# Two DRAM tensors instead of one for the transposed input of a hybrid attention and RG-LRU layer

## The chip, the cores and the metric

The kernel runs on the 8 cores of one Trainium2 chip, the same program on each, with its own stream of the batch and its own inputs. The metric is the device time in microseconds of the slowest core. The kernel before took 874.03 us as the median of 3 runs (871.01, 874.03, 874.98). The profiled execution is a fourth run, of 870.35 us.

## The reference

One layer of a streaming encoder, for one prompt of 2048 frames and two running samples of 32 frames on each core:

```python
z = jnp.einsum('btd,de->bte', x, w_in) + b_in
q, k, v, g_attn, x_lru, g_lru = jnp.split(z, SPLIT_POINTS, axis=-1)
o_attn = _attn_prompt(q, k, v, sinks)            # 128-frame window, 16 query heads on 4 key heads
xc = conv_b + sum(conv_in[:, j:j + T] * conv_w[j] for j in range(CONV_WIDTH))
h = _rglru(xc, h0, w_ga, b_ga, w_gx, b_gx, lam)
u = jnp.concatenate([o_attn * jax.nn.silu(g_attn), h * jax.nn.silu(g_lru)], axis=-1)
y = _layer_norm(DEEPNORM_ALPHA * x + jnp.einsum('bte,ed->btd', u, w_out), ln_g, ln_b)
```

The input projection contracts over the 2048 features of x, so TensorE wants x with the features on the partitions: that is the transposed x that the change is about. The output adds x itself, which is read in its own layout from another tensor (`xp`).

## The kernel before, in words

The 2048 prompt frames are worked in two passes of 1024; the second pass carries the 64 sample frames too, so it has 1088 columns. Each pass has a projection stage (34 blocks of 128 output features, 16 slices of 128 contraction rows each, with the value tiles, attention and recurrence woven in between by a hand-written list of steps) and an output projection (`y_part`, L680), in 512-column groups that VectorE adds to x and normalises.

The transposed x of one pass lives in the SBUF tile `xT`, 128 partitions x 16 slices x 1088 columns in bf16. Every slice `xT[:, k, :]` is filled by one DMA that GpSimd issues (`xload`, L1219) and that turns float32 into bf16 on its way. In DRAM the tensor `xt` is `[16, 128, 2112]` in float32: a slice is 128 rows of 2112 numbers (8448 bytes), of which pass 0 wants the first 1024 (4096 bytes) and pass 1 the last 1088 (4352 bytes).

The opening of pass 0 is another form of projection (`ko`, L531): the first four blocks are computed together, slice by slice. GpSimd issues, for each k, the load of the four blocks' weights of slice k (`w4`, L1222, 256 KB in DRAM, 128 KB in SBUF) and the load of x slice k (512 KB in DRAM, 256 KB in SBUF), both counted on the semaphore `xT_in[k]`. TensorE waits for both and then issues 8 matmuls. Behind these 32 DMAs, in the same queue, stand the weights of the next blocks (`wload`, L1215, 1 MB each in DRAM), the gate weights and the value weights (L1233, L1240). Later on, L1252 loads the lower half of the output weights: `woB[:, q, :]` from `woutb_d[:, q * 2048:(q + 1) * 2048]`, that is 128 rows of 8192 bytes that lie 65,536 bytes apart in DRAM.

Pass 1's 16 x slices are issued at the end of pass 0's list in `prog_pool`, after the waits for the end of pass 0's projections and for the two normalisation tables (`ln_in`); TensorE is in pass 0's output projection then, and reads them first at the start of pass 1's projections, block 0 (L548, the wait for 48 in `ip_half`).

Of the kernel before, what the change touches and what calls it, by code (L numbers as in the profile page):

```python
# [14 lines left out]
D = 2048  # L15
SEQ = 2048
NPP = 1024
NS = 32
NCOL = NPP + 2 * NS
# [282 lines left out]
def build():  # L302
    nc = bass.Bass("TRN2", target_bir_lowering=False, dynamic_dma_scratch_size=4096)

    def din(name, shape):
        return nc.dram_tensor(name, shape, F32, kind="ExternalInput").ap()
# [1 line left out]
    def dout(name, shape):  # L308
        return nc.dram_tensor(name, shape, F32, kind="ExternalOutput").ap()

    xt_d = din("xt", [16, 128, SEQ + 2 * NS]); xp = din("xp", [SEQ, D]); xs = din("xs", [2 * NS, D])
    ck = din("ck", [2, 128, 256]); cv = din("cv", [2, 128, 256])
    w4_d = din("w4", [16, 128, 128 * KOUT]); cst_d = din("cst", [128, 170])
    win = din("win", [NBLK, 128, 2048]); wv_d = din("wv", [128, 4096]); wouta_d = din("wouta", [4, 128, 4096]); woutb_d = din("woutb", [128, 16384])
# [14 lines left out]
    def sb(name, shape, dt, at=None):  # L329
        size = int(np.prod(shape[1:])) * (2 if dt == BF16 else 4)  # L330
        size = (size + 31) // 32 * 32
        if at is None:
            at = place["at"]
            place["at"] = at + size
        return nc.alloc_sbuf_tensor_at("s_" + name, shape, dt, offset=at)
# [3 lines left out]
    xT = sb("xT", [128, 16, NCOL], BF16)  # L339
# [86 lines left out]
    xT_in = [Sig(nc, "xT%d_loaded" % k) for k in range(16)]  # L426
# [77 lines left out]
    def wtile(p, i):  # L504
        s = PL.slot[(p, i)]
        return wb[:, s, :] if s < 3 else wx[:, s - 3, :]
# [703 lines left out]
    def prog_pool(e):  # L1210
        def wload(p, i):
            before = PL.before[(p, i)]
            if before is not None:
                e.wait_ge(ip_done.sem, PL.ip[(before[0], WBLK[before[1]], len(GROUPS[before[0]]) - 1)])
            w_in_s[PL.slot[(p, i)]].on(e.dma_start(out=wtile(p, i), in_=win[i]), 16)  # L1215

        def xload(p, k):
            n = NPP if p == 0 else NCOL
            xT_in[k].on(e.dma_start(out=xT[:, k, 0:n], in_=xt_d[k, :, p * NPP:p * NPP + n]), 16)  # L1219

        for k in range(16):
            xT_in[k].on(e.dma_start(out=w4[:, k, :], in_=w4_d[k]), 16)  # L1222
            xload(0, k)
        for p in range(2):
            if p == 0:
                for i in (4, 5, 6):
                    wload(0, i)
            else:
                wload(1, 3)
                wload(1, 4)  # L1230
                for s, n in zip(y_out, STORES):
                    e.wait_ge(s.sem, 16 * n)
            wg_in.on(e.dma_start(out=wg[:].rearrange("p a c e -> p (a c e)"), in_=wg_d), 16)  # L1233
            if p == 0:
                wload(0, 7)
                c_idb.on(e.dma_start(out=identb[:], in_=ident_d), 16)
                wload(0, 8)
            else:
                wload(1, 5)
            wv_in.on(e.dma_start(out=wv[:].rearrange("p k n -> p (k n)"), in_=wv_d), 16)  # L1240
            if p == 1:
                for s in range(2):
                    ck_in.on(e.dma_start(out=ckst[:, s, :], in_=ck[s]), 16)
                    cv_in.on(e.dma_start(out=Vc[:, s, :, 0:64], in_=cv[s].rearrange("t (h d) -> t h d", h=4)), 16)
            nxt = 9 if p == 0 else 6
            for st in STEPS[p]:
                if st[0] == "ev" and st[2] == len(GROUPS[p]) - 1:
                    while nxt < NBLK and (PL.before[(p, nxt)][0] < p or PL.before[(p, nxt)][1] <= WBLK.index(st[1])):
                        wload(p, nxt)
                        nxt += 1  # L1250
                        for q in WOB_AT.get((p, nxt), ()):
                            woB_in.on(e.dma_start(out=woB[:, q, :], in_=woutb_d[:, q * 2048:(q + 1) * 2048]), 16)  # L1252
            assert nxt == NBLK
            e.wait_ge(lr_d.sem, NLD * (8 * p + 7) + 1)
            for cg in range(4):
                if cg == 1:
                    e.wait_ge(lr_d.sem, NLD * 8 * (p + 1))
                if cg == 3:
                    e.wait_ge(gt_d.sem, PL.gate_end[p])
                woA_in[cg].on(e.dma_start(out=woA[:, cg, :, :].rearrange("p k n -> p (k n)"), in_=wouta_d[cg]), 16)  # L1260
            if p == 0:
                for i in range(3):
                    wload(1, i)
                e.wait_ge(v_mm.sem, PL.vn[(0, 7)])
                e.wait_ge(ip_done.sem, PL.ip_end[0])
                e.wait_ge(ln_in.sem, 32)
                for k in range(16):
                    xload(1, k)
# [239 lines left out]
```

## Time and profile before

| | before |
|---|---|
| median of 3 runs | 874.03 us (871.01 to 874.98) |
| the profiled execution | 870.35 us |
| its span, slowest core | 869.3 us (the cores: 861.9 to 869.3) |
| TensorE busy | 826.1 us, 95% |
| VectorE, ScalarE, GpSimd busy | 66%, 56%, 8% |
| GpSimd's DMA queue | 60.33 MB in 19,728 packets |
| the x slices, pass 0 | 16 DMAs of 256 KB in SBUF, 17.9 us median to landing |
| the x slices, pass 1 | 16 DMAs of 272 KB in SBUF, 28.4 us median to landing |

TensorE is busy for 95% of the span, so the time is TensorE's work plus the few places in which it stands. "To landing" is counted from the issue, so it holds the time that a DMA stood behind earlier ones in its queue; what a DMA costs in a full queue is the distance between two landings. The sizes that the profile gives are those on the SBUF side, in bf16; on the DRAM side it is twice as much.

### The profile page before, as it was taken

What the parts mean: (1) busy time and instruction counts of PE and PEld (TensorE: products, weight loads), DVE (VectorE), ACT (ScalarE), POOL (GpSimd) and SP (SyncE); (2) the same over time, 40 slices, a digit from 0 to 9 for tenths busy, and PEclk for the clock granted to TensorE, in tenths of its full rate; (3) what the DMA queues carried; (4) which work ended last, traced back from release to release, by engine and by line L of the source; (5) the groups of instructions that cost most, each with busy time, mean ns of one, the idle gap of its engine ahead of it and who ended that gap; (6) DMA issues with size and microseconds to landing.
All of it is one profiled execution on the core that took longest, in us unless ns stands there. A gap on an engine that the chain in (4) does not pass through costs nothing.

```text
span 869.3 us, 15093 instructions; the slowest of 8 cores (861.9 to 869.3 us)
## 1 busy us (share of the span) xinstructions
PE 826.1 (95%) x4732; PEld 433.2 (50%) x4732; DVE 571.8 (66%) x1280; ACT 486.9 (56%) x1100; POOL 73.3 (8%) x141
## 2 busy tenths in 40 slices
PE   5779999999999999899999999999999999999994
PEld 1235644444444444344566765656565665344442
DVE  2024598989889811665732559989899996048654
ACT  0055299997978801121246368989898985022211
POOL 9002000000000010300020000000000000000000
PEclk9999999999999999899999999999999999999997
DMA  9999799878678599998598327667767647896422
GB/s 125 158 194 169 124 115 135 130 108 104 104 111 111 96 164 233 240 215 215 194 180 141 50 48 119 108 99 113 109 108 98 106 82 125 161 333 236 178 97 73
DMA packets 99206, 121.93 MB, mean 140 GB/s; under 512 B 75116, under 2 KB 78700, under 8 KB 93240
## 3 DMA queue, kind: packets, MB, share of 16 engines
q0 software_dynamic: 19728, 60.33, 46.3%
q1 hardware_dynamic: 79400, 60.64, 29.0%
q8 instruction: 39, 0.64, 0.3%
q14 instruction: 39, 0.32, 0.1%
HBM read 145.71 MB, written 18.14 MB: 188 GB/s over the span
## 4 chain that ended last, share of the span: by engine, by line
PE 75%; DMA 12%; DVE 4%; issue 3%; ACT 3%; POOL 2%; SPq 0%; DVEq 0%; ACTq 0%; POOLq 0%
PE p_PS L548 51%; PE p_PS L680 13%; DMA s_woA<-wouta 5%; DMA s_lnb<-lnb 4%; DMA s_xT<-xt 3%; PE p_PS L561 3%; PE p_PS L670 3%; PE p_PS L636 2%; PE p_PS L603 2%; DVE s_yy L1170 1%; POOL s_w L1222 1%; POOL s_xT L1219 1%; DVE s_yy L1186 1%; ACT s_junk L905 1%; DVE s_xc L978 0%
## 5 line engine op out<-in xcount | busy, mean ns | idle before, releaser
L548 PE MATMUL p_PS<-s_xT,s_wb 128*128 128x512 bf16 (+2 forms) x2528 | 461.9, 339 | 1.0 <-DMA s_wb<-win 1.0
L548 PEld LDWEIGHTS p_PS<-s_xT,s_wb 128*128 128x128 bf16 x2528 | 242.8, 98 | 190.7 <-issue 8.7
L905 ACT ACTIVATE s_junk<-s_yy,s_lnst 128x2048 bf16<-128x2048 f32 (+1 forms) x17 | 33.2, 1952 | 206.6 <-DVE s_lnst L1201 206.6
L680 PE MATMUL p_PS<-s_woB,s_uT 128*128 128x512 bf16 x512 | 120.5, 383 | 5.7 <-DVE s_yy L1186 4.3
L680 PE MATMUL p_PS<-s_woA,s_uT 128*128 128x512 bf16 x512 | 121.9, 386 | 3.3 <-DMA s_woA<-wouta 3.3
L874 ACT ACTIVATE s_Pe<-s_ssc,s_negm 128x193 bf16<-128x193 f32 (+3 forms) x272 | 118.6, 447 | 3.1 <-DVE s_negm L1050 2.0
L1186 DVE SCALAR_TENSOR_TENSOR s_yy<-s_yy,p_PS 128x512 f32<-128x512 f32 x66 | 43.3, 683 | 91.1 <-DMA s_yy<-xp 68.9
L680 PEld LDWEIGHTS p_PS<-s_woA,s_uT 128*128 128x128 bf16 x512 | 50.8, 99 | 66.6 <-issue 8.7
L680 PEld LDWEIGHTS p_PS<-s_woB,s_uT 128*128 128x128 bf16 x512 | 50.1, 98 | 67.4 <-issue 8.8
L1046 DVE TENSOR_TENSOR s_ssc<-p_PS,s_bias 128x384 f32<-128x384 f32 (+3 forms) x136 | 66.8, 533 | 25.1 <-PE p_PS L636 22.0
L1215 POOL DMA_DIRECT2D s_wb<-win x62 | 33.4, 549 | 564.4 <-PE p_PS L548 556.8
L922 DVE SCALAR_TENSOR_TENSOR s_gbuf<-s_tA,s_gbuf 128x512 f32<-128x512 f32 (+2 forms) x40 | 23.4, 591 | 65.7 <-ACT s_gbuf L818 65.3
L1050 DVE TENSOR_REDUCE s_negm<-s_ssc 128x2 f32<-128x386 f32 (+3 forms) x136 | 66.3, 528 | 0.0
L816 ACT ACTIVATE s_tA<-p_PS,s_bth 128x512 f32<-128x512 f32 (+2 forms) x80 | 48.6, 608 | 30.1 <-PE p_PS L548 23.6
L978 DVE SCALAR_TENSOR_TENSOR s_xc<-s_xl,s_cst,s_xc 128x1024 f32<-128x1024 f32 (+1 forms) x48 | 63.0, 1313 | 1.7
L1073 DVE TENSOR_SCALAR s_P<-s_Pe,s_rinv 128x192 bf16<-128x192 bf16 (+3 forms) x272 | 53.6, 260 | 1.6 <-DMA s_PTs<-s_P 0.8
L874 ACT ACTIVATION_READ_ACCUMULATOR s_Pe<-s_ssc,s_negm 128x1 f32 x272 | 53.0, 195 | 0.0
L531 PE MATMUL p_PS<-s_xT,s_w 128*128 128x512 bf16 x128 | 32.6, 404 | 17.2 <-DMA s_xT<-xt 17.2
L1170 DVE SCALAR_TENSOR_TENSOR s_yy<-s_yy,s_lnst,s_lng 128x2048 f32<-128x2048 f32 x16 | 37.3, 2334 | 11.9 <-DMA s_lnb<-lnb 11.9
L809 ACT ACTIVATE s_xl<-p_PS,s_cst 128x512 f32<-128x512 f32 (+1 forms) x32 | 19.5, 623 | 43.7 <-PE p_PS L531 38.4
L799 ACT ACTIVATE s_QT<-p_PS,s_btq 128x512 bf16<-128x512 f32 (+2 forms) x40 | 23.8, 609 | 34.7 <-PE p_PS L548 34.6
L1175 DVE SCALAR_TENSOR_TENSOR s_yy<-s_yy,s_lnst,s_lnb 128x2048 f32<-128x2048 f32 (+1 forms) x17 | 37.7, 2225 | 2.9 <-DVE s_yy L1170 2.9
(136 smaller groups left out, 779.7 us busy)
## 6 DMA issues: line engine op xcount, KB each, us to landing
s_wb<-win POOLq DMA_DIRECT2D x62, 512.0 KB, 6.3
s_yy<-xp SPq DMA_DIRECT2D x16, 1024.0 KB, 11.4
yp<-s_yy SPq DMA_DIRECT2D x15, 1024.0 KB, 5.9
s_woA<-wouta POOLq DMA_DIRECT2D x8, 1024.0 KB, 14.1
s_xT<-xt POOLq DMA_DIRECT2D x16, 272.0 KB, 28.4
s_xT<-xt POOLq DMA_DIRECT2D x16, 256.0 KB, 17.9
s_woB<-woutb POOLq DMA_DIRECT2D x8, 512.0 KB, 17.2
s_w<-w POOLq DMA_DIRECT2D x16, 128.0 KB, 16.3
```

The source lines that it names most:

```text
L548: ins = e.matmul(PS[:, b, 0:hi - lo], lhsT=wpart(p, i, k), rhs=xT[:, k, lo:hi], start=(k == 0), stop=(k == 15))
L680: ins = e.matmul(PS[:, b, :], lhsT=uT[:, k, t * 128:t * 128 + 128], rhs=rhs, start=(k == 8), stop=(k == 7))
L816: t_a.on(e.activation(out=tA[s % 2][:, 0:hi - lo], in_=src, func=AF.Tanh, bias=bih, scale=0.5))
L874: ins = e.activation(out=Pe[:, u % 2, w, 0:nk + 1], in_=ssc[:, u % 2, w, ko_:ko_ + nk + 1], func=AF.Exp, bias=negm[:, u % 2, w:w + 1], acc ...
L905: ysq_a.on(e.activation(out=junk[:, 0:w], in_=yy[:, yb, 0:w], func=AF.Square, bias=lnst[:, yb, 5:6], accum_out=lnst[:, yb, 6:7]))
L978: cv_d.on(e.scalar_tensor_tensor(out=xc[:, 0:w], in0=xl[:, i:i + w], scalar=cw[:, c, i:i + 1], in1=xc[:, 0:w], op0=ALU.mult, op1=ALU.add))
L1046: sb_d.on(e.tensor_tensor(out=ssc[:, u % 2, 2 * h:2 * h + 2, ko_:ko_ + nk], in0=src[:, :, 0:nk], in1=bias[:, 4 * j + 2 * h:4 * j + 2 * h + ...
L1050: mx_d.on(e.tensor_reduce(out=negm[:, u % 2, 2 * h:2 * h + 2], in_=ssc[:, u % 2, 2 * h:2 * h + 2, ko_:ko_ + nk + 1], axis=AX.X, op=ALU.max ...
L1073: ins = e.tensor_scalar(out=P[:, u % 2, w, at:at + nk], in0=Pe[:, u % 2, w, 0:nk], scalar1=rinv[:, u % 2, w:w + 1], scalar2=1.0, op0=ALU.m ...
L1170: m = tail_d.on(e.scalar_tensor_tensor(out=yy[:, yb, 0:w], in0=yy[:, yb, 0:w], scalar=lnst[:, yb, 5:6], in1=g[:, 0:w], op0=ALU.add, op1=AL ...
L1175: tail_d.on(e.scalar_tensor_tensor(out=yy[:, yb, lo:hi], in0=yy[:, yb, lo:hi], scalar=lnst[:, yb, 7:8], in1=bb[:, lo:hi], op0=ALU.mult, op ...
L1186: n = yev_d.on(e.scalar_tensor_tensor(out=part, in0=part, scalar=ALPHA, in1=PS[:, (t % 2) * 4 + cg, :], op0=ALU.mult, op1=ALU.add, accum_o ...
```

## The change

`xt` becomes two tensors, `xt0` of `[16, 128, 1024]` and `xt1` of `[16, 128, 1088]`. A slice's 128 rows then follow each other without a gap: 512 KB in one block for pass 0, 544 KB for pass 1. The host writes the two tensors; the number, order, engine, size, destination and semaphores of the DMAs are the same, and every engine's list of instructions is the same in kind and order.

```diff
-    xt_d = din("xt", [16, 128, SEQ + 2 * NS]); xp = din("xp", [SEQ, D]); xs = din("xs", [2 * NS, D])
+    xt_d = [din("xt0", [16, 128, NPP]), din("xt1", [16, 128, NCOL])]; xp = din("xp", [SEQ, D]); xs = din("xs", [2 * NS, D])
...
         def xload(p, k):
             n = NPP if p == 0 else NCOL
-            xT_in[k].on(e.dma_start(out=xT[:, k, 0:n], in_=xt_d[k, :, p * NPP:p * NPP + n]), 16)
+            xT_in[k].on(e.dma_start(out=xT[:, k, 0:n], in_=xt_d[p][k]), 16)
...
         in_maps.append({
-            "xt": xt, "xp": x_prompt[b], "xs": xsb,
+            "xt0": np.ascontiguousarray(xt[:, :, 0:NPP]), "xt1": np.ascontiguousarray(xt[:, :, NPP:]), "xp": x_prompt[b], "xs": xsb,
```

## Rows read from the trace of the kernel before

**Rows 1.** Span and granted TensorE clock, fastest and slowest core.
```profile
core 0: 861.9 us, clock 0.991
core 5: 869.3 us, clock 0.987
```

**Rows 2.** The page's chain that ended last, by engine and by line.
```profile
PE 75%; DMA 12%; DVE 4%; issue 3%; ACT 3%; POOL 2%; SPq 0%; DVEq 0%; ACTq 0%; POOLq 0%
PE p_PS L548 51%; PE p_PS L680 13%; DMA s_woA<-wouta 5%; DMA s_lnb<-lnb 4%; DMA s_xT<-xt 3%; PE p_PS L561 3%; PE p_PS L670 3%; PE p_PS L636 2%; PE p_PS L603 2%; DVE s_yy L1170 1%; POOL s_w L1222 1%; POOL s_xT L1219 1%; DVE s_yy L1186 1%; ACT s_junk L905 1%; DVE s_xc L978 0%
```

**Rows 3.** Who waited for whom: total us, times, longest.
```profile
PE p_PS L531 <- DMA s_xT<-xt: 17.2, 13, 9.0
```

**Rows 4.** TensorE's timeline, opening: start us, us, instruction, idle before.
```profile
9.02 10.02 PE L531 MATMUL p_PS<-s_xT,s_w 128*128 128x512 bf16 x32 [9.02 <-DMA s_xT<-xt]
...
47.97 1.89 PE L531 MATMUL p_PS<-s_xT,s_w 128*128 128x512 bf16 x8 [1.63 <-DMA s_xT<-xt]
50.83 10.52 PE L548 MATMUL p_PS<-s_xT,s_wb 128*128 128x512 bf16 x48 [0.98 <-DMA s_wb<-win]
```

**Rows 5.** L1219's first and last x load of pass 0: issue, landing.
```profile
L1219 POOL DMA_DIRECT2D s_xT<-xt x1: 535/535/535, 2.2 to 2.2; - x1
DMA to landing us min/median/max: 6.7/6.7/6.7
...
L1219 POOL DMA_DIRECT2D s_xT<-xt x1: 793/793/793, 17.8 to 17.8; - x1
DMA to landing us min/median/max: 30.0/30.0/30.0
```

**Rows 6.** L1252 (woB): first load; then the fifth and sixth.
```profile
L1252 POOL DMA_DIRECT2D s_woB<-woutb x1: 535/535/535, 75.9 to 75.9; - x1
DMA to landing us min/median/max: 13.5/13.5/13.5
...
L1252 POOL DMA_DIRECT2D s_woB<-woutb x2: 557/562/567, 78.1 to 78.6; - x2
DMA to landing us min/median/max: 23.7/25.2/26.8
```

**Rows 7.** Windows: PE, PEld, DVE, ACT, POOL busy; PEclk, DMA share, GB/s.
```profile
19.00:48.00 29.00, 20.82 (x90) 7.89 (x90) 0.00 (x0) 0.00 (x0) 3.81 (x8) 1.00 1.09 160
78.00:98.00 20.00, 20.00 (x158) 15.24 (x157) 10.56 (x16) 3.70 (x5) 1.21 (x3) 1.00 1.04 171
```

**Rows 8.** L1215's first three weight loads in pairs, then L1233's (wg).
```profile
L1215 POOL DMA_DIRECT2D s_wb<-win x2: 802/806/810, 18.3 to 18.8; - x2
DMA to landing us min/median/max: 32.3/33.5/34.8
...
L1215 POOL DMA_DIRECT2D s_wb<-win x2: 810/814/818, 18.8 to 19.3; - x2
DMA to landing us min/median/max: 34.8/36.4/38.1
...
L1233 POOL DMA_DIRECT2D s_wg<-wg x1: 827/827/827, 19.9 to 19.9; - x1
DMA to landing us min/median/max: 42.6/42.6/42.6
```

**Rows 9.** DMA queues from 50 to 73 us: packets, MB, share.
```profile
q0 software_dynamic: 864, 3.01, 82.2%
q1 hardware_dynamic: 416, 1.31, 20.3%
```

**Rows 10.** L1219's last two x loads of pass 1.
```profile
L1219 POOL DMA_DIRECT2D s_xT<-xt x2: 626/630/634, 359.2 to 359.7; - x2
DMA to landing us min/median/max: 43.8/44.2/44.6
```

**Rows 11.** TensorE's timeline where pass 1 begins.
```profile
425.50 24.87 PE L548 MATMUL p_PS<-s_xT,s_wb 128*128 128x512 bf16 x156
```

## The prediction, as it was written before the changed kernel ran

> **What bounds the kernel now.** I read the cores first: 861.9 us on the fastest and 869.3 us on the slowest, the granted clock at 0.987 to 0.991 [rows 1]. The chain that ended last comes next. It is TensorE for 75% and DMA for 12%, and within the DMA part the loads of transposed x have 3% of the span, 26 us, beside the output weights with 5% and a normalisation table with 4% [rows 2]. So the loads that the change touches are on the chain in one place; the waits say which. TensorE waited for x 17.2 us in all, in 13 waits, all at L531, the opening; 9.0 us of it is the first wait [rows 3]. There is no such wait at L548 of pass 1.
>
> The timeline shows the opening: the first matmul starts at 9.02 us, the last slice's eight at 47.97 us after a wait of 1.63 us, they take 1.89 us, and the next block waits 0.98 us for its own weights until 50.83 us [rows 4]. Sixteen slices at TensorE's 1.89 us would be 30.2 us; the stage takes 49.9 - 9.0 = 40.9 us. So the opening goes at the pace of its DMAs. That pace from the landings: the first x slice is issued at 2.2 and lands 6.7 us later, at 8.9 us; the last at 17.8 + 30.0 = 47.8 us [rows 5]. 15 steps in 38.9 us are 2.59 us per slice, for 768 KB in DRAM (512 KB of x, 256 KB of `w4`). Issue doesn't set it: the last is issued 30 us before it lands.
>
> **The change part by part.** Nothing is added, removed or moved: the same DMAs in the same order on the same queue with the same waits. What changes is where the 128 rows of a slice lie, 4096 bytes apart in place of 8448 (pass 1: 4352), and the DRAM addresses of whatever is laid out behind `xt`. Rows keep their length, and in SBUF the destination is still one run of 2048 (2176) bytes in each of 128 partitions, so I expect as many packets as before.
>
> Pass 0. The term is 15 steps times the change of a step. The trace has no x load from an unbroken block, so I bound it by the neighbouring loads of the same queue, all float32 in DRAM and bf16 in SBUF.
>
> The best comparison is `woB`, because it is strided too, at 65,536 bytes: its first load lands at 75.9 + 13.5 = 89.4, its sixth at 78.6 + 26.8 = 105.4 us, 3.20 us per MB [rows 6]. At that pace 768 KB take 2.40 us. The other view agrees: 171 GB/s written in the `woB` stretch against 160 in the opening [rows 7]. So rows 64 KB apart are no hindrance to a pace that is 7% above the opening's. What remains of that 7% is either the shorter rows (2 and 4 KB against 8 KB), which stay, or the gap after each x row, which goes.
>
> Fast end: the first weight load behind the x slices comes from an unbroken block and lands at 18.3 + 32.3 = 50.6 us, 2.8 us after the last x slice for 1 MB [rows 5, 8]. 0.75 of it is 2.10 us per slice, so 15 x (2.10 - 2.59) = -7.4 us. TensorE would not yet be the limit, with 1.89 us per slice.
>
> Slow end: nothing excludes a loss, since the 16 DMA engines then read at distances that are powers of two. The next unbroken loads land at 18.8 + 34.8 = 53.6, 19.3 + 38.1 = 57.4 and 19.9 + 42.6 = 62.5 us, steps of 3.0, 3.8 and 5.1 us per MB [rows 8]. The last of them shared the engines with SP's loads, a fifth of their time [rows 9]. The 3.8 us make 2.85 us per slice, +3.9 us; the mean of the three, 3.97 us, makes 2.98 us and +5.8 us.
>
> Between these ends the value I take is a third of the way to `woB`'s pace, the nearest row in kind: 15 x (2.40 - 2.59) = -2.9 us would say that the gap is all that holds the opening back, zero that only the row length does. The rows favour the second, since `woB`'s own gap is the larger, so I put it at -1.0 us.
>
> What is late next: the gain passes through whole. The weights for L548 stand behind the x slices in the same queue, so they come earlier by the same amount, and the wait of 0.98 us [rows 4] stays. The gate weights and the value weights shift with them. SP's loads of that stretch wait for the end of the opening's matmuls, so they shift too. From there TensorE, at 95% busy, carries the shift to the end.
>
> Pass 1 costs nothing and gives nothing. Its last slice is issued at 359.7 and lands 44.6 us later, at 404.3 us [rows 10]; TensorE starts pass 1 at 425.50 us [rows 11]. That is 21 us of cover under the output projection. If these 16 loads, issued over 8 us, were to land even 15 us later, TensorE wouldn't see it. They run beside the row loads of x and the stores of y, for which only VectorE and the queues wait.
>
> The rows of `woB` bear on a sentence of the Trainium skill ("Perfetto Trace Analysis", section "Contiguity and DMAs"): "Contiguity only matters within an SBUF partition line for DMA transfers". By that rule alone the change is worth exactly nothing, 874.0 in place of 873.0 us; the trace agrees as far as `woB`'s 65,536-byte gaps go.
>
> The sum: -1.0 us in pass 0, 0 in pass 1. The profiled execution was 870.35 us with a span of 869.3 us, so 1.05 us lie outside it; the sum gives a span of 868.3 and an execution of 869.35 us. It stood 3.7 us under the median, 874.03 us. Measured against the median I forecast 873.0 us.
>
> **The rivals.**
>
> No change beyond noise is the forecast. A difference under 0.5%, 4.4 us, can't be told from none in this kernel, whose three runs spread over 4.0 us.
>
> Faster: the gap in DRAM does cost, since each of the rows starts afresh somewhere else, and an unbroken block is read at the first weight load's pace of 2.10 us per slice. Then -7.4 us, 866.6 us. For it: the opening has the slowest pace per byte of the two stretches in [rows 7]. Against it: `woB`, with gaps eight times as wide, is faster than the opening, and 2.10 us is the best of four gaps, measured once. The Trainium skill has a rule on this side ("DMA: Bandwidth & Descriptors", section "Latency and other measured facts"): power-of-two row pitches in DRAM of some MiB cost a copy up to half its rate, and its advice is to pad them or to lay tiles out contiguously. The pitch here was 8448 bytes, and no row here shows such a loss.
>
> Slower: the unbroken rows are 4096 bytes apart, so engines that work on every fourth row read 16,384 bytes apart in step, and meet in the same part of DRAM, where 8448-byte rows fell on different ones. Its place is the opening, its price the mean pace of the unbroken loads behind it, 2.98 us per slice: +5.8 us, 879.8 us. It decides from 2.88 us per slice on (15 x 0.29 = 4.4). Against it: `w4`, weights and `woB` have power-of-two distances too, and the first two weight loads did 2.8 and 3.0 us per MB [rows 8].
>
> Either side: with two tensors in place of one, tensors behind them get other addresses, and neighbouring cores may meet in DRAM more or less often all through the kernel. The same program ends at 861.9 us on one core and at 869.3 us on another [rows 1], so up to 7.4 us lie in such circumstances: 866.6 or 881.4 us if the slowest core were to move by all of that.
>
> The change not doing what it says: each slice may be one block in DRAM and still be moved as 128 rows, as the SBUF side demands. I hold this for nearly certain; it is part of the forecast.
>
> **How the numbers follow.** No measurable change 0.76, at 873.0 us; the fast rival 0.10, at 866.6; the slow rival 0.06, at 879.8; moved addresses 0.08, half each way. So faster 0.14, same 0.76, slower 0.10. The likeliest case alone spans 869.7 (874.0 less the 2.9 of `woB`'s pace, less 1.4 from run to run) to 877.0 (the runs' upper end of 875.0 and some 2 us of the slow end). Taking in half of either side's outer cases gives 868.3 to 878.0 us.
>
> **What would show it.** Right: 15 steps between the landings of L1219's first and last load within 2.4 to 2.7 us, TensorE's wait at L531 within 2 us of 17.2, the start of L548 within 3 us of 50.83 us, as many packets on GpSimd's queue as before, no wait of TensorE for x in pass 1, and the spans elsewhere unmoved. Wrong: a step at 2.3 us or less, with the wait at L531 down to 13 us or less (the fast rival); a step at 2.88 us or more (the slow one); or an opening as before and a shift in the stretches of TensorE behind it (moved addresses). Fewer and longer packets would say that an unbroken block is moved differently, which none of my cases holds.

## The result: 0.3% faster, below what counts as a change

The changed kernel took 870.56 us (median of 17 runs) against 873.71 us of the kernel before (17 runs); the ratio is 0.9968 with a 95% interval of 0.9958 to 0.9977. That is 3.2 us in the medians, 2.8 us by the ratio: a real gain, since the interval leaves out 1, but within the 0.5% that the prediction set as its bound for "same". One of the 17 runs of the changed kernel, of 1015.42 us, was in a slower state, with one die's granted clock at 0.81 to 0.83, and the ratios here leave such runs out. The forecast was 873.0 us, in a range of 868.3 to 878.0 us.

Cores of the changed kernel, then the page's chain and its line on GpSimd's queue; [rows 1, 2] answer to them:

```profile
core 2: 868.1 us, clock 0.986
core 6: 858.4 us, clock 0.993
...
PE 76%; DMA 12%; DVE 3%; issue 3%; ACT 2%; POOL 2%; DVEq 0%; SPq 0%; ACTq 0%; POOLq 0%; another core or an unknown queue 0%
...
q0 software_dynamic: 19728, 60.33, 46.9%
```

The slowest core is another one (2 in place of 5), its clock is as before, and the queue moves the same 19,728 packets: a block that is unbroken in DRAM is still moved row by row.

The opening, by TensorE's timeline and its waits (the changed kernel, core 2; [rows 3, 4] answer):

```profile
7.48 7.09 PE L531 MATMUL p_PS<-s_xT,s_w 128*128 128x512 bf16 x24 [7.48 <-DMA s_xT<-xt]
...
44.54 1.89 PE L531 MATMUL p_PS<-s_xT,s_w 128*128 128x512 bf16 x8 [1.70 <-DMA s_xT<-xt]
47.99 10.52 PE L548 MATMUL p_PS<-s_xT,s_wb 128*128 128x512 bf16 x47 [1.56 <-DMA s_wb<-win]
60.91 0.59 PE L603 MATMUL p_PS<-s_xcb,s_wg 128*128 128x512 bf16 x2 [2.40 <-DMA s_wg<-wg]
...
PE p_PS L531 <- DMA s_xT<-xt: 14.8, 13, 7.5
```

TensorE starts 1.5 us earlier (7.48 against 9.02), the last slice 3.4 us earlier, and L548 2.8 us earlier. The first and last x load of pass 0 by issue and landing, on the same core ([rows 5] of before):

```profile
L1219 POOL DMA_DIRECT2D s_xT<-xt x1: 537/537/537, 2.2 to 2.2; - x1
DMA to landing us min/median/max: 5.1/5.1/5.1
...
L1219 POOL DMA_DIRECT2D s_xT<-xt x1: 785/785/785, 17.9 to 17.9; - x1
DMA to landing us min/median/max: 26.6/26.6/26.6
```

They land at 7.3 and 44.5 us: 15 steps of 2.48 us, where it was 2.59, and the first landing 1.6 us earlier.

A single core says little about 3 us, so here are the starts of the same places in the mean of the eight cores of each profiled execution, read from the timelines (the differences are taken before rounding):

| us, mean of 8 cores | before | changed | difference |
|---|---|---|---|
| first matmul (L531) | 9.2 | 8.0 | -1.1 |
| L548, first block after the opening | 51.2 | 49.0 | -2.2 |
| L561, value tiles of pass 0 | 82.6 | 79.6 | -2.9 |
| L680, output projection of pass 0 | 307.3 | 304.5 | -2.8 |
| L548 of pass 1 | 423.8 | 421.4 | -2.4 |
| L680 of pass 1 | 729.4 | 727.3 | -2.1 |
| end of the span | 866.2 | 864.2 | -2.0 |

The gain is there by the value tiles; 2.0 of its 2.9 us are left at the end. These are one execution of each kernel, and the same kernel on another chip moves too: profiled again, the kernel before starts L548 at 51.7 us (chip A below) and the changed kernel at 50.9 us (chip C). Nothing comes in pass 1, which was covered, as [rows 10, 11] said. These are the 16 loads of pass 1 in the changed kernel, and where TensorE wants them:

```profile
L1219 POOL DMA_DIRECT2D s_xT<-xt x16: 535/565/621, 348.6 to 356.5; - x16
DMA to landing us min/median/max: 7.0/25.1/42.7
...
422.10 4.16 PE L548 MATMUL p_PS<-s_xT,s_wb 128*128 128x512 bf16 x20
```

The last lands at 356.5 + 42.7 = 399.2 us, 23 us early.

### The profile page after: what moved, and what is told of

It is laid out like the page before. It is cut to its first block, busy times and chain, and to the rows that moved or that the text cites. A ratio compares the mean times of both kernels' runs of the same rounds, so it can differ in the third digit from the quotient of the medians.

```text
span 868.1 us, 15010 instructions; the slowest of 8 cores (858.4 to 868.1 us)
## 1 busy us (share of the span) xinstructions
PE 820.9 (95%) x4649; PEld 432.9 (50%) x4732; DVE 571.7 (66%) x1280; ACT 487.2 (56%) x1100; POOL 73.2 (8%) x141
## 3 DMA queue, kind: packets, MB, share of 16 engines
q0 software_dynamic: 19728, 60.33, 46.9%
## 4 chain that ended last, share of the span: by engine, by line
PE 76%; DMA 12%; DVE 3%; issue 3%; ACT 2%; POOL 2%; DVEq 0%; SPq 0%; ACTq 0%; POOLq 0%; another core or an unknown queue 0%
PE p_PS L548 50%; PE p_PS L680 15%; DMA s_woA<-wouta 5%; DMA s_wg<-wg 5%; PE p_PS L561 3%; PE p_PS L670 3%; DMA s_lnb<-lnb 2%; PE p_PS L636 2%; PE p_PS L603 1%; DVE s_yy L1170 1%; POOL s_w L1222 1%; POOL s_xT L1219 1%; DVE s_yy L1186 1%; ACT s_junk L905 1%; PE p_PS L692 0%
## 5 line engine op out<-in xcount | busy, mean ns | idle before, releaser
L548 PE MATMUL p_PS<-s_xT,s_wb 128*128 128x512 bf16 (+2 forms) x2475 | 456.9, 338 | 5.4 <-DMA s_wb<-win 1.8
L548 PEld LDWEIGHTS p_PS<-s_xT,s_wb 128*128 128x128 bf16 x2528 | 242.7, 98 | 192.0 <-issue 10.1
L680 PE MATMUL p_PS<-s_woA,s_uT 128*128 128x512 bf16 x500 | 121.5, 388 | 5.3 <-DMA s_woA<-wouta 4.5
L680 PE MATMUL p_PS<-s_woB,s_uT 128*128 128x512 bf16 x503 | 119.7, 383 | 4.9 <-DVE s_yy L1186 3.5
L680 PEld LDWEIGHTS p_PS<-s_woA,s_uT 128*128 128x128 bf16 x512 | 50.9, 100 | 68.6 <-issue 11.1
L1046 DVE TENSOR_TENSOR s_ssc<-p_PS,s_bias 128x384 f32<-128x384 f32 (+3 forms) x136 | 66.8, 532 | 25.3 <-PE p_PS L636 22.1
L680 PEld LDWEIGHTS p_PS<-s_woB,s_uT 128*128 128x128 bf16 x512 | 50.1, 98 | 66.0 <-issue 7.4
L1215 POOL DMA_DIRECT2D s_wb<-win x62 | 33.2, 546 | 560.7 <-PE p_PS L548 553.2
L816 ACT ACTIVATE s_tA<-p_PS,s_bth 128x512 f32<-128x512 f32 (+2 forms) x80 | 48.7, 608 | 30.0 <-PE p_PS L548 23.6
L531 PE MATMUL p_PS<-s_xT,s_w 128*128 128x512 bf16 x126 | 31.5, 395 | 14.9 <-DMA s_xT<-xt 14.8
```

The source lines that it names most:

```text
L548: ins = e.matmul(PS[:, b, 0:hi - lo], lhsT=wpart(p, i, k), rhs=xT[:, k, lo:hi], start=(k == 0), stop=(k == 15))
L680: ins = e.matmul(PS[:, b, :], lhsT=uT[:, k, t * 128:t * 128 + 128], rhs=rhs, start=(k == 8), stop=(k == 7))
L816: t_a.on(e.activation(out=tA[s % 2][:, 0:hi - lo], in_=src, func=AF.Tanh, bias=bih, scale=0.5))
L1046: sb_d.on(e.tensor_tensor(out=ssc[:, u % 2, 2 * h:2 * h + 2, ko_:ko_ + nk], in0=src[:, :, 0:nk], in1=bias[:, 4 * j + 2 * h:4 * j + 2 * h + ...
```

## The experiments

The runs were made on three chips, on which the kernel before took 874.1 (chip A), 877.6 (chip B) and 878.5 us (chip C), so each ratio is against the kernel before on its own chip, and starts in us are compared within a chip unless it is said otherwise. The kernel before was profiled on chip A alone of the three. The diffs are against the changed kernel and are cut to the parts that matter; where `xt_d` keeps more columns than a pass wants, `xload` takes the first n, and the host's arrays follow. Theory G is that the gap behind each row costs time; the others are named in the expectations.

**Which half, and is it the addresses (chip B).** Four kernels, each an edit of `xt_d` and of the source of `xload`.

Pass 0 unbroken, pass 1 as before:

```diff
-    in_=xt_d[p][k]
+    in_=xt_d[0][k] if p == 0 else xt_d[1][k, :, NPP:NPP + n]
```

> Pass 0 reads its x slices from unbroken blocks, pass 1 from rows 8448 bytes apart as before. Theory G (the gap behind each row costs time in the opening, nothing else does): the ratio is that of the changed kernel, 0.997; L548 starts at 48 to 50.2 us in the mean of the cores (before 51.2, after 49.0). Theory M (the gain comes from pass 1's loads or the traffic around them): ratio 1.000, L548 at 51. Theory A (moved addresses of the other tensors): no firm number, since the addresses move in another way.

Measured: 0.9975 (0.9958 to 0.9991), L548 at 50.4 us in the mean of the cores, 0.2 us outside the 48 to 50.2.

Pass 1 unbroken, pass 0 as before:

```diff
-    in_=xt_d[p][k]
+    in_=xt_d[0][k, :, 0:n] if p == 0 else xt_d[1][k]
```

> Pass 1 alone reads unbroken blocks, pass 0 the rows 8448 bytes apart. Theory G with the prediction's account of pass 1 (21 us of cover): ratio 1.000, L548 at 51 us. Theory M (pass 1's faster loads free the row loads of x and the stores of y, and the end comes earlier): ratio 0.997 with L548 at 51 us.

Measured: 1.0024 (1.0004 to 1.0043), L548 at 54.6 us. So the gain belongs to pass 0, and theory M falls. Both theories had put L548 at 51 us; the opening is 3.6 us later than that, which neither explains.

One tensor of the old size, with the same blocks in it:

```diff
-    xt_d = [din("xt0", [16, 128, NPP]), din("xt1", [16, 128, NCOL])]
+    xt_d = din("xt", [16 * 128 * (SEQ + 2 * NS)])      # pass 0's 16 blocks, then pass 1's
```

> One DRAM tensor of the old size holds the 16 blocks of pass 0 and then the 16 of pass 1, so every other tensor lies as before and only the order of the rows inside this one differs. Theory G: ratio 0.997 and L548 at 48 to 50.2 us, as in the changed kernel. Theory A: ratio 1.000 and L548 at 51 us.

Measured: 0.9953 (0.9933 to 0.9974), L548 at 50.4 us. The gain needs no second tensor.

Two tensors, both with the old rows of 8448 bytes:

```diff
-    xt_d = [din("xt0", [16, 128, NPP]), din("xt1", [16, 128, NCOL])]
+    xt_d = [din("xt0", [16, 128, SEQ + 2 * NS]), din("xt1", [16, 128, SEQ + 2 * NS])]
...
-    in_=xt_d[p][k]
+    in_=xt_d[p][k, :, p * NPP:p * NPP + n]
```

> Two DRAM tensors, one for each pass, each of the full 2112 columns, so that the rows of both passes are still 8448 bytes apart; the number of tensors is the changed kernel's and what lies behind them moves by 17 MB. Theory G: ratio 1.000, L548 at 51 us. Theory A: a shift of some us either way, the opening's pace away from 2.59 us per slice.

Measured: 1.0023 (1.0006 to 1.0040), L548 at 54.0 us. Two tensors alone bring nothing, and theory G's 51 us is missed by 3 us here too. With the one-tensor kernel before it, this says that moved addresses are not the cause of the gain; whether they cost the two strided kernels their 0.2% was put to a further run (below).

**What kind of gap (chip A).** The kernel before again, and two other row distances for pass 0 with pass 1 unbroken.

> The kernel before once more, for its trace on the chip of these runs. Theory G: its opening is like those of the two kernels with strided rows in pass 0, so L548 starts at 54 us in the mean of the cores and the x packets of pass 0 are as slow as theirs; the ratio is 1.000. If it starts at 50 to 51 us instead, the two strided kernels were slow for another reason, and theory G loses its main support.

Measured: 0.9997 (0.9984 to 1.0009), L548 at 51.7 us, so not the 54 us expected from chip B's strided kernels. By the expectation's own words theory G loses its main support with that: the two strided kernels on chip B were later for another reason than the rows' distance alone. What they have and this kernel hasn't is a second tensor, and another chip.

```diff
-    xt_d = [din("xt0", [16, 128, NPP]), din("xt1", [16, 128, NCOL])]
+    xt_d = [din("xt0", [16, 128, 2048]), din("xt1", [16, 128, NCOL])]     # rows 8192 bytes apart
```

> Pass 0's rows of 4096 bytes lie 8192 bytes apart, a gap of one row; pass 1 is unbroken. Theory G (any gap breaks the stream): as the kernel before, ratio about 1.000 and L548 some 3 us later than with unbroken rows. Theory O (it is the odd distance of 8448 bytes, 8192 + 256, that hurts, and distances of whole powers of two are fine): as the changed kernel, ratio 0.996.

Measured: 1.0020 (1.0002 to 1.0037), L548 at 54.3 us. Not faster, and slower by an interval that just leaves out 1: theory O, which blamed the odd distance, falls. That L548 is 2.6 us later than in the kernel before can't be put down to the 8192 bytes, because this kernel has two tensors and the kernel before has one: the three kernels with two tensors and rows 8448 bytes apart start L548 as late, at 54.0 to 54.6 us (on the other chips). The fair comparison is the next kernel, on the same chip and with two tensors too.

```diff
-    xt_d = [din("xt0", [16, 128, NPP]), din("xt1", [16, 128, NCOL])]
+    xt_d = [din("xt0", [16, 128, NCOL]), din("xt1", [16, 128, NCOL])]     # rows 4352 bytes apart
```

> Pass 0's rows of 4096 bytes lie 4352 bytes apart, a gap of 256 bytes; pass 1 is unbroken. Theory G, in its strict form: as before, 1.000. Theory L (rows that start on 4096-byte boundaries are read faster, wherever they lie): this is as slow as before, and the 8192 kernel as fast as the changed one. Theory D (what counts is how far the rows spread): as the changed kernel, 0.996.

Measured: 0.9961 (0.9947 to 0.9976), L548 at 48.7 us, 5.6 us before the 8192 kernel and 3.1 us before the kernel before. As fast as unbroken blocks, with a gap of 256 bytes behind each row and rows that start on no 4096-byte boundary. Theory G in its strict form and theory L fall: being unbroken is not what brings the gain.

**The far gap, and repeats (chip C).**

```diff
-    xt_d = [din("xt0", [16, 128, NPP]), din("xt1", [16, 128, NCOL])]
+    xt_d = [din("xt0", [128, 16 * NPP]), din("xt1", [16, 128, NCOL])]
...
-    in_=xt_d[p][k]
+    in_=xt_d[0][:, k * NPP:(k + 1) * NPP] if p == 0 else xt_d[1][k]       # rows 65,536 bytes apart
```

> Pass 0's rows of 4096 bytes lie 65,536 bytes apart, as woB's of 8192 bytes do; pass 1 is unbroken. Theory S (a run of 4096 bytes that stands alone, with its neighbour a page or more away, costs some 20 ns more, however far away the neighbour is): x packets at 233 to 240 ns, ratio 1.000 to 1.003, L548 at 51 to 54 us. The prediction's reasoning from woB (distance doesn't cost): x packets at 215 ns, ratio 0.996. Theory F (the farther the worse): above 250 ns and ratio above 1.004.

Measured: 0.9965 (0.9949 to 0.9981), L548 at 50.8 us, x packets at 239 ns. This fits none of the three: the packets are as slow as theory S said, and the time is as good as the changed kernel's.

> The changed kernel once more, on the chip of the runs beside it: ratio 0.995 to 0.998, L548 at 49 us in the mean of the cores, x packets at 215 ns, and the first weight packet of any DMA engine 2 to 3 us before the last x packet ends (5.2 us in the kernel before).

Measured: 0.9977 (0.9957 to 0.9998), L548 at 50.9 us, packets at 219 ns, 2.8 us of lead (explained below). The ratio and the lead came as expected; L548 was 1.9 us later than the 49 us of the first profile.

> Pass 1 unbroken, pass 0 strided, once more on another chip. If the 1.0024 of the first time came from where the tensors lie (a second tensor moves the others), it comes again, 1.001 to 1.004, with L548 some 2 us later than in the kernel before; if it was noise, the ratio is 0.999 to 1.001 and L548 at 51 to 52 us.

Measured: 1.0011 (0.9994 to 1.0028), L548 at 54.6 us. The opening is as late as on chip B, and 3.7 us later than the changed kernel's beside it; whether it is slower than the kernel before, this run leaves open.

**What tells the early openings from the late ones.** The packets of GpSimd's queue can be told apart by size: 1024 bytes for `w4`, 2048 for x, 4096 for the weight loads behind them. Means over the eight cores, computed from the packet records (a dash stands for a chip that is not on record); times in us from a common point (the queue's first packet at 5.0). "90% ended" is the time by which 90% of the 4096 packets of x and `w4` had ended, and the lead is the time from the start of the first weight packet to the end of the last x packet:

| kernel | chip | distance of pass 0's rows | x packet, ns | w4 packet, ns | 90% ended | first weight packet starts | last x packet ends | lead | ratio |
|---|---|---|---|---|---|---|---|---|---|
| changed | - | 4096 | 215 | 122 | 40.9 | 44.7 | 46.6 | 1.9 | 0.9968 |
| pass 0 only | B | 4096 | 221 | 125 | 41.9 | 45.4 | 47.8 | 2.5 | 0.9975 |
| one tensor | B | 4096 | 217 | 128 | 41.8 | 45.2 | 47.8 | 2.6 | 0.9953 |
| changed, again | C | 4096 | 219 | 126 | 42.0 | 45.3 | 48.1 | 2.8 | 0.9977 |
| changed, `woB` in blocks | C | 4096 | 219 | 126 | 41.9 | 45.2 | 47.8 | 2.5 | 0.9957 |
| 4352 | A | 4352 | 215 | 124 | 41.2 | 44.1 | 46.7 | 2.7 | 0.9961 |
| 65536 | C | 65,536 | 239 | 116 | 43.1 | 45.9 | 48.7 | 2.8 | 0.9965 |
| before | - | 8448 | 238 | 116 | 42.6 | 44.3 | 49.5 | 5.2 | 1 |
| before, again | A | 8448 | 239 | 118 | 43.0 | 44.6 | 50.0 | 5.4 | 0.9997 |
| two strided | B | 8448 | 247 | 120 | 44.4 | 45.5 | 52.2 | 6.8 | 1.0023 |
| pass 1 only | B | 8448 | 246 | 121 | 44.6 | 45.8 | 52.8 | 7.0 | 1.0024 |
| pass 1 only, again | C | 8448 | 244 | 123 | 44.6 | 45.2 | 52.8 | 7.6 | 1.0011 |
| 8192 | A | 8192 | 233 | 120 | 42.8 | 42.8 | 52.1 | 9.3 | 1.0020 |

The weights stand behind x in the queue. If each DMA engine works through it in order, a weight packet that starts while x packets are still under way belongs to an engine that is done with its share of x, and the lead is how far the first engine is ahead of the last. The records don't name a packet's engine, so this reading is argued and not shown. The lead separates the list: 2.8 us or less in every kernel that gained, 5.2 us or more in every one that didn't. The x packet alone does not: 239 ns in the 65,536 kernel that gained, 233 ns in the 8192 kernel that didn't.

But the pace of the whole queue moved as well. From the kernel before to the changed one, 90% of the packets had ended 1.7 us earlier and the last x packet 2.9 us earlier, so over half of the gain is pace, and the rest is that the last packets lag less behind the others. The mean packets say the same, x and `w4` taken together: 238 + 116 ns before, 215 + 122 ns in the changed kernel. That is 17 ns less for a pair, and with 128 pairs on each of 16 engines an estimate of 2.2 us. On chip A the 4352 kernel against the kernel before gives 1.8 us at 90% and 3.3 us at the last. On chips B and C the 90% column parts the kernels that gained (41.8 to 43.1) from those that didn't (44.4 to 44.6) by itself.

What the lag can do alone shows in the 8192 kernel: at 90% it is 0.2 us ahead of the kernel before on its chip, and its last x packet ends 2.1 us later. The 65,536 kernel is the other way round: 1.0 us behind the changed kernel of chip C at 90%, 0.6 us at the last, and as early at L548 (50.8 against 50.9 us). The last x slice landed 0.3 to 0.9 us after the end of the last x packet in all these kernels, so TensorE sees pace and lag together.

The profile's own views bear both out. Windows of 19 to 44 us on the slowest core (PE, PEld, DVE, ACT, POOL busy, then clock, DMA share, GB/s), first of the kernel before and of the changed kernel, whose waits at L531 were 17.2 and 14.8 us:

```profile
19.00:44.00 25.00, 18.73 (x81) 7.11 (x80) 0.00 (x0) 0.00 (x0) 3.81 (x8) 1.00 1.10 156
...
19.00:44.00 25.00, 19.18 (x80) 7.11 (x80) 0.00 (x0) 0.00 (x0) 3.87 (x8) 1.00 1.10 163
```

then of the kernel with rows 8192 bytes apart, with its wait at L531, its last x load and where L548 starts:

```profile
19.00:44.00 25.00, 18.29 (x80) 6.90 (x78) 0.00 (x0) 0.00 (x0) 3.81 (x8) 1.00 1.11 164
...
PE p_PS L531 <- DMA s_xT<-xt: 23.1, 11, 10.2
...
L1219 POOL DMA_DIRECT2D s_xT<-xt x1: 793/793/793, 17.8 to 17.8; - x1
DMA to landing us min/median/max: 35.0/35.0/35.0
...
52.88 1.89 PE L531 MATMUL p_PS<-s_xT,s_w 128*128 128x512 bf16 x8 [2.26 <-DMA s_xT<-xt]
55.55 8.79 PE L548 MATMUL p_PS<-s_xT,s_wb 128*128 128x512 bf16 x40 [0.78 <-DMA s_wb<-win]
```

and of the kernel with rows 65,536 bytes apart:

```profile
19.00:44.00 25.00, 18.81 (x80) 7.12 (x80) 0.00 (x0) 0.00 (x0) 3.81 (x8) 1.00 1.10 156
...
PE p_PS L531 <- DMA s_xT<-xt: 16.6, 12, 8.5
```

So the gain of the change is to be seen in the rate: 163 GB/s where it was 156. But the rate alone misleads. The 8192 kernel moves the most bytes per second of the four, 164 GB/s, and TensorE waits longest, 23.1 us; its last x slice lands at 52.8 us. The 65,536 kernel moves 156 GB/s, as the kernel before, and TensorE waits 16.6 us. A part of it is that weight packets count in the window. Without them, in the mean of the cores, x and `w4` moved 155 GB/s in the kernel before, 159 in the changed, 154 in the 8192 and 157 in the 65,536 kernel.

**Row length.** On top of the change, slices 2 to 13 were loaded two at a time, from rows of 8192 bytes (x) and 4096 bytes (`w4`), into a tile with rows of 1024 columns:

```diff
+    xT_in[k].on(e.dma_start(out=w4[:, k:k + 2, :].rearrange("p k n -> p (k n)"), in_=w4p_d[j]), 16)
+    xT_in[k].on(e.dma_start(out=xT0[:, k:k + 2, :].rearrange("p k n -> p (k n)"), in_=xp_d[j]), 16)
```

> On top of the change, slices 2 to 13 of pass 0 are loaded two at a time, x as rows of 8192 bytes and w4 as rows of 4096 bytes, from unbroken blocks, so that 96 x packets and 96 w4 packets on each DMA engine become 48 and 48 of twice the size. Theory R (row length holds the rest of the opening back, by a fixed cost of some 25 ns for each packet, from 173 ns for 4 KB and 324 ns for 8 KB): 96 packets less x 25 ns = 2.4 us less on each engine, so L548 2 us earlier than with the change, ratio 0.993 to 0.994. If the bytes alone set the pace: as the changed kernel, 0.996.

Measured: 0.9957 (0.9941 to 0.9973), the first block after the opening (L553 in this file) at 47.5 us in the mean of the cores, 1.2 us before the 4352 kernel's 48.7 us on the same chip and 1.5 us before the changed kernel's 49.0 us in its own profile. The windows of the slowest core show the wider stream:

```profile
19.00:44.00 25.00, 19.44 (x86) 8.14 (x87) 0.00 (x0) 0.00 (x0) 0.00 (x0) 1.00 1.06 170
```

It moves 170 GB/s against 163, at a DMA share of 1.06 where it was 1.10. Theory R's 25 ns come from the medians of the packets, 173 and 324 ns for x and weight packets in the kernel before: two short ones take 22 ns more than a long one. The direction is as expected, the size somewhat over half of the 2 us. The ratio missed the expected 0.993 to 0.994 and can't be told from the changed kernel's 0.9968. Row length seems to be a small part of what is left; the pairs also make 20 DMAs of 32, so it is not shown alone.

**`woB` from unbroken blocks.** On top of the change:

```diff
-    in_=woutb_d[:, q * 2048:(q + 1) * 2048]
+    in_=woutb_d[q]
```

> The changed kernel with woB's eight loads from unbroken blocks too. Theory S says that rows of 8192 bytes are long enough alone: woB's packets stay at 390 to 397 ns and the sixth of the six loads lands as late as before, 26 to 27 us after its issue. Theory G (any break costs): packets below 385 ns and the sixth lands 2 us earlier. Either way TensorE doesn't wait for them: ratio as the changed kernel, 0.997.

Measured: 0.9957 (0.9937 to 0.9977), beside 0.9977 (0.9957 to 0.9998) for the changed kernel on the same chip, two intervals that overlap. The 4096-byte packets that started from 78 to 98 us, in the `woB` stretch, took 400 ns in the mean of the cores, against 402 ns in the changed kernel there, and the sixth load landed 26.3 to 29.3 us after its issue on the eight cores, against 25.3 to 28.2 us. For rows of 8192 bytes, 65,536 bytes apart, unbroken blocks are worth nothing that these runs can tell, as the prediction read from [rows 6, 7].

## Why the prediction was right, and where it was not

The time lies in the forecast range and in the likeliest case's own, and the change stayed under the 0.5%. What did not hold is that a difference of this size can't be told from none: over 17 runs of each kernel the interval of 0.9958 to 0.9977 leaves out 1. The direction was forecast, the size was not: -1.0 us stood for what is -2.8 us by the ratio. The -1.0 us was set at a third of the way to `woB`'s pace, and no row gave that third, so that the time came so near the forecast owes something to luck and to a bound of 4.4 us that was wide against every term but those of the rivals.

What bounds the opening was right: TensorE's wait for x went down from 17.2 to 14.8 us. So was the path of the gain: 2.2 us at L548, 2.8 us at the output projection, 2.0 us at the end, in the mean of the cores. The wait for the weights at L548 stayed, as foreseen (1.4 us where it was 1.2, in the mean of the cores). L603, the first gate matmul, needs the gate weights, which stand in the same queue. On the slowest core before it waited there for ScalarE:

```profile
PE p_PS L603 <- ACT s_xcb L826: 1.9, 1, 1.9
```

and on the slowest core of the changed kernel for the DMA:

```profile
PE p_PS L603 <- DMA s_wg<-wg: 2.4, 1, 2.4
```

That is 0.5 us more on these two cores (the weights land at 19.9 + 40.6 = 60.5 us, where it was 62.5). In the mean of the eight cores the wait is 1.8 us where it was 2.1, so no gain was lost there and the gate weights did shift with the rest, as the prediction said. Pass 1 gave nothing, with 23 us of cover. The packets were as many as before.

The term for pass 0 was mis-sized: -1.0 us stood for it, -2.2 us came by L548. The larger part is a term that the sum left at nothing without a reason. It counted the 15 steps between the landings and left the first landing out, which in the mean of the cores came 1.1 us earlier (7.9 where it was 9.0 us). The 15 steps themselves shrank by 0.10 us each in the mean of the cores, -1.4 us (0.11 us each on the slowest cores, -1.7 us), within the 2.9 us that `woB`'s pace allowed but over the third of it that was taken. The wait for the weights at L548, 0.2 us longer, took back a little.

The step behind the sizing was weak, too: "rows 64 KB apart are no hindrance" was borne out for the time, for `woB` and in the 65,536 kernel (whose x packets were slow all the same, 239 ns), and did not carry over to rows 8448 bytes apart. I took the wider gap as the harder case. The runs show that the distance acts in no such order: 4096, 4352 and 65,536 bytes are good, 8192 and 8448 are not. And a view that I compared, the GB/s of a stretch, speaks for the pace of all packets. That pace is over half of the gain; the lag of the last packets, which is the rest, doesn't show in it.

Of the rivals, the fast one (2.10 us per slice, -7.4 us) was too large by far, though its direction was right. The slow one was wrong here, and so was its reason: rows 4096 and 65,536 bytes apart, both powers of two, gained. Rows 8192 bytes apart, a power of two as well, put L548 at 54.3 us, 5.6 us behind the 4352 kernel on the same chip, but the two-tensor kernels with rows 8448 bytes apart are as late. Moved addresses as the cause of the gain fell with the one-tensor kernel. The tests that the prediction named: the step of 2.4 to 2.7 us came out at 2.48; the start of L548 within 3 us of 50.83 held, at 47.99; the wait at L531 within 2 us of 17.2 was missed by 0.4 us.

The sentence of the Trainium skill ("Perfetto Trace Analysis", section "Contiguity and DMAs") that contiguity matters only within an SBUF partition line would have given exactly nothing. The runs agree with it in this form: a gap of 256 bytes in DRAM costs nothing. They don't agree if it is read as saying that the layout in DRAM is free: between rows 4352 bytes apart (0.9961) and 8192 bytes apart (1.0020), both on chip A and with two tensors, lies 0.6% of the kernel's time.

What stays open: why some distances slow the packets and let the last of them lag (the records don't name the engine of a packet, so which ones lag was not seen), and whether a second tensor costs something where the rows are strided. Three runs with rows 8448 bytes apart gave 1.0023, 1.0024 and 1.0011, with no profile of the kernel before on those two chips, and the 8192 kernel's 1.0020 may hold the same cost. With unbroken rows it costs nothing that shows: on chip B one tensor and two both start L548 at 50.4 us.

## What to carry to other kernels

Where an engine waits for each slice of a stream, judge the stream by the landings of its slices, and not by GB/s alone: the rate rose with the gain (156 to 163 GB/s), but the strided kernel with the highest rate, 164 GB/s, had the longest wait. The distance between rows in DRAM is a free parameter of the host's layout; at the five distances tried here its effect was neither monotone nor about being unbroken. Count the first landing as a step of its own when summing such a change. And a gain in a DMA-bound opening passed nearly whole through a kernel that is bound by TensorE afterwards (2.2 us at L548, 2.0 us at the end), but 3 us in 870 show only in many runs, or in a mean over all cores.

## What the runs showed of the hardware that I had not expected

The same 128 rows of 4096 bytes, moved in the same packets, differ by their distance in DRAM: x packets took 215 to 221 ns with rows 4096 or 4352 bytes apart, 233 to 247 ns with 8192, 8448 or 65,536 bytes. The lead of the first weight packet over the end of the last x packet was 1.9 to 2.8 us at 4096, 4352 and 65,536 bytes, 5.2 to 7.6 us at 8448 and 9.3 us at 8192. The two do not go together. The kernels that gained had the short lead, and the start of the next block followed the sum of both, the end of the last x packet.
